# Attention in a two-layer streaming encoder: where the scores two tiles ahead stand among TensorE's work

**Trace summary.** One profiled execution on the slowest core, in us unless ns is written; L12 is line 12 of the kernel. 1 busy time (PEld: TensorE's weight loads), 2 busy tenths in 40 slices (PEclk: granted clock), 3 DMA queues, 4 the chain that ended last, 5 costly groups with the idle time before them and its releaser, 6 DMA issues.

```text
span 2998.3 us, 51939 instructions
## 1 busy us (share of the span) xinstructions
PE 2896.3 (97%) x18516; PEld 2778.7 (93%) x18516; DVE 2268.2 (76%) x3435; ACT 1222.4 (41%) x2361; POOL 1094.5 (37%) x726
## 2 busy tenths in 40 slices
PE   6999998999999999999999999999999999999997
PEld 5999996999998999999999788989989999999996
DVE  7999985777728888877888866656368788788787
ACT  4333334555416533333333754444256233332324
POOL 2333445566331334443334222111214333344332
PEclk9999998999999999999999999999999999999999
DMA  7455654121110111111111030102201111111111
GB/s 280 163 176 178 210 196 165 57 58 50 37 43 30 48 50 42 49 49 54 44 49 50 29 125 29 37 30 80 79 29 49 51 43 49 48 49 49 49 49 59
DMA packets 87017, 225.75 MB, mean 75 GB/s; under 512 B 9436, under 2 KB 41124, under 8 KB 85860
## 3 DMA queue, kind: packets, MB, share of 16 engines
q1 hardware_dynamic: 46948, 139.10, 13.8%
q10 hardware_dynamic: 39936, 84.86, 8.3%
HBM read 192.59 MB, written 31.35 MB: 75 GB/s over the span
## 4 chain that ended last, share of the span: by engine, by line
PE 78%; DVE 9%; issue 5%; ACT 4%; DMA 2%; ACTq 1%; POOL 0%; SPq 0%; DVEq 0%; POOLq 0%
PE PS L375 14%; PE PS L378 13%; PE PS L379 13%; PE PS L1754 6%; PE PS L1758 6%; PE PS L1757 6%; DVE CV L3410 4%; PE PS L999 2%; PE PS L2646 2%; PE PS L1015 2%; PE PS L505 2%; DVE PS L879 1%; PE PS L2630 1%; PE PS L1071 1%; ACT CV L3247 1%
## 5 line engine op out<-in xcount | busy, mean ns | idle before, releaser
L371 POOL TENSOR_TENSOR WL<-RAW,WH 128x1024 fp32r<-128x1024 f32 x192 | 500.6, 2607 | 1031.1 <-ACT WH L366 1031.0
L375 PE MATMUL PS<-HH,WH 128*128 128x352 f32 x2120 | 698.7, 330 | 35.0 <-issue 15.8
L379 PE MATMUL PS<-HH,WL 128*128 128x352 f32 x2120 | 685.9, 324 | 0.0
L378 PE MATMUL PS<-HL,WH 128*128 128x352 f32 x2120 | 685.3, 323 | 0.0
L375 PEld LDWEIGHTS PS<-HH,WH 128*128 128x128 f32 x2120 | 401.6, 189 | 53.4 <-issue 43.3
L378 PEld LDWEIGHTS PS<-HL,WH 128*128 128x128 f32 x2120 | 402.7, 190 | 1.5
L379 PEld LDWEIGHTS PS<-HH,WL 128*128 128x128 f32 x2120 | 402.1, 190 | 0.0
L366 ACT ACTIVATE WH<-RAW 128x1024 fp32r<-128x1024 f32 x199 | 210.4, 1057 | 456.3 <-PE PS L375 355.4
L2173 DVE SCALAR_TENSOR_TENSOR X<-PS,ADA,X 128x352 f32<-128x352 f32 (+1 forms) x704 | 319.8, 486 | 84.6 <-PE PS L379 80.3
L379 PE MATMUL PS<-FH,WL 128*128 128x352 f32 x960 | 310.7, 324 | 0.0
L375 PE MATMUL PS<-FH,WH 128*128 128x352 f32 x960 | 310.4, 323 | 0.0
(11 more groups left out here) (395 smaller groups left out, 6269.1 us busy)
## 6 DMA issues: line engine op xcount, KB each, us to landing
RAW<-ws SPq DMA_DIRECT2D x199, 512.0 KB, 3.3
ADR<-wada ACTq DMA_DIRECT2D x72, 512.0 KB, 4.7
scr<-V ACTq DMA_DIRECT2D x32, 528.0 KB, 3.0
X<-xT SPq DMA_DIRECT2D x3, 1408.0 KB, 20.7
OUTT<-scr SPq DMA_DIRECT2D x1, 4224.0 KB, 14.5
y<-X SPq DMA_DIRECT2D x6, 704.0 KB, 4.8
AD0R<-wada SPq DMA_DIRECT2D x8, 512.0 KB, 12.7
AD<-wada SPq DMA_DIRECT2D x2, 2048.0 KB, 14.7
```

Source lines behind the costliest of these rows:

```text
L371: e.tensor_tensor(WL[u][:, :], RAW[:, u, :], WH[u][:, :].bitcast(fp32), ALU.subtract).then_inc(lo_done, 1)
L375: mm = e.matmul(out, WH[w][:, c:c + 128], mh, start=first, stop=False)
L378: e.matmul(out, WH[w][:, c:c + 128], ml, start=False, stop=False)
L379: return e.matmul(out, WL[w][:, c:c + 128], mh, start=False, stop=last)
```

**Old kernel.**

| | us |
|---|---|
| median of 3 runs | 2997.74 (2997.24 to 2998.72) |
| the profiled execution, its own time | 3000.06 |
| its span, first to last instruction | 2998.3 |
| TensorE busy in the span | 2896.3 (97%) |
| VectorE busy | 2268.2 (76%) |
| ScalarE busy | 1222.4 (41%) |
| GpSimd busy | 1094.5 (37%) |

**Computes.**

```python
kv_up = (ckv_all @ p['kv_w_up']).reshape(B, past + L, MLA_HEADS, MLA_NOPE + MLA_V)
k_nope, v_all = kv_up[..., :MLA_NOPE], kv_up[..., MLA_NOPE:]
...
s = jnp.einsum('bqhn,bkhn->bhqk', qn, k_nope) + jnp.einsum('bqhr,bkr->bhqk', qp, k_pe)
s = s.astype(jnp.float32) * MLA_SCALE
allowed = k_chunk[None, :] <= (qpos // CHUNK)[:, None]
p = jax.nn.softmax(jnp.where(allowed, s, -jnp.inf), axis=-1).astype(v.dtype)
return jnp.einsum('bhqk,bkhv->bqhv', p, v)
```

**Modification.** In a step with a piece of the next head, TensorE's scores of step x + 2 move from in front of the piece to behind it. The first tile of head 4 keeps its scores in front of the V pieces. Nothing else is changed; lines from L2668 on move down by one.

```diff
             for x in range(NX):
                 h, t = divmod(x, NQ)
                 pe_weights(e, x)
-                if x + 2 < NX:
+                if (h, t) == (HALF, 0):
                     pe_score(e, x + 2)
-                if (h, t) == (HALF, 0):
                     for b in range(NV):
                         pe_v(e, 1, b)
                 if h + 1 < HEADS and t < len(KCH):
                     pe_k(e, h + 1, t)
                 if h + 1 < HEADS and t in Q_AT:
                     pe_q(e, h + 1, Q_AT[t])
+                if x + 2 < NX and (h, t) != (HALF, 0):
+                    pe_score(e, x + 2)
                 pe_ov(e, x)
```

**Estimate beforehand.** TensorE was taken to bound the attention heads, busy 276.84 of 288 us. New waits for bank 7 sum to 44.1 us in 34 waits; 3000.06 + 44.1 = 3044.2, less 2.3 to the median, gives 3041.8 us, range 3034 to 3054.

**Outcome.** Change in run time: +1.4%.

The change makes the kernel slower: a median of 3043.43 us (four runs, 3042.24 to 3045.04) against 2997.66 us of the kernel before on the same chip (four runs, 2997.24 to 2998.72). The ratio is 1.0144, interval 1.0131 to 1.0156. The forecast was 3041.8 us with a range of 3034 to 3054. The profiled execution took 3042.24 us, its span 3040.4 us at a mean granted clock of 0.989.

A forecast was written before the change was run, and what follows sets the result against it.

The forecast's parts named there:

- q1 or q2: Next head's second and third query pieces, at tiles 6 and 8: no wait, since the tile ahead has no piece.
- hand-back: From VectorE's last cast emptying bank 7 to TensorE's next piece: taken as 0.14 us, bounds 0.05 and 0.25.
- k0: Next head's first key piece, at tile 0: a new wait of 1.10 us per head, none in head 0.
- The first V piece of head 4: In head 4's first tile, it waits on q2 in bank 7, for 0.14 us.
- The last head: Head without pieces: expected to stay as it was, with no new waits.
- Waits of the outputs: Sign against the prediction: waits of the products with V (L2646) growing past the 13 of now.
- The empty bank: Rival: VectorE empties bank 7 in time, no piece waits, and the time stays 2997.7 us; chance 0.04.
- covers: TensorE's time in outputs and transposes ahead of a piece: 0.87, 0.36, 0.69, 1.02, 1.35 us for k0 to q0.
- The clock at k1: Rival: clock falls at the second key piece (tile 1) of each of seven heads, 10.5 us more, 3052.3 us; chance 0.14.
- the lone wait of 1.6 us: TensorE wait in the attention stage before the change, without a clock fall; the 1.75 us gap at k1 was likened to it.
- A: Experiment's theory for tiles 2, 4 and 6: scores lie between, so no piece waits; 2998 us, 2995 to 3002.
- the rule mended: Experiments' later rule: a piece waits only while the previous piece's casts outlast the TensorE work between the two.

The follow-up runs named there:

- The casts put first: Changed kernel with VectorE's two casts of a piece ahead of the maximum, except head 4's first tile: 3011.04 us, 1.0036 of the kernel before.
- a second bank: Changed kernel with the key pieces of tiles 0 and 2 in PSUM bank 5 instead of 7: 3012.22 us, 1.0048 of the kernel before.
- The experiment on that tile: Changed kernel with the scores again in front of the piece at tile 8 of head 6: 3044.52 us, stage 330.93 us.
- the second maximum: Changed kernel with 34 extra unused reductions, VectorE's maximum taken twice ahead of the awaited casts: 3084.45 us; the same in the kernel before: 3000.39 us.
- tiles 2, 4 and 6: Kernel before with the scores moved behind the piece at tiles 2, 4 and 6 only: 3008.18 us, 1.0022 of the kernel before.
- tiles 4 and 6: Kernel before with the scores moved behind the piece at tiles 4 and 6 only: 3002.27 us beside 2999.69 us of before.
- two other kernels: The changed kernel with key pieces of tiles 0 and 2 in bank 5 (3012.22 us), and with the maximum taken twice (3084.45 us).

**Why the prediction was right, and where it was off.**

**The mechanism** was right: no added work, VectorE's list unchanged, and so two casts behind a late maximum in front of a bank that is wanted at once. The waits stand at L375, released by the subtractions, none at q1 or q2, the longest 1.4 us as drawn where 1.6 was said, in all 32.7 us where 39 was said: a wait is drawn 0.24 us short and not 0.15, and the hand-back is shorter. The casts put first and a second bank each take back some 31 to 34 of 44 us.

**The terms.** From tile 7 to tile 7 of neighbouring heads the growth of the stage was:

| | forecast | measured |
|---|---|---|
| head 0 | 5.59 | 5.07 |
| heads 1, 2, 3, 5, 6, each | 6.69 | 6.35 to 6.41 |
| head 4 | 5.05 | 4.86 |
| last head | 0 | 2.59 |
| sum | 44.1 | 44.39 |

*The hand-back* was taken as 0.14 us. At the key pieces it measured 0.05 us (1910.09 + 0.52 to 1910.66), which was the lower bound given. Four times 0.09 less makes a full head 6.33 us, what was measured. At k0 it was 0.15 us (1906.08 + 0.52 to 1906.75), as taken.

*The first V piece of head 4* was given a wait of 0.14 us. No list shows one, 33 waits and not 34; but from the start of the outputs ahead of it (L2646 at 1985.44) to the piece (L2575 at 1987.41) it is 1.97 us, and was 1.84 before (1963.42 to 1965.26). The 0.13 us are there, too short for a gap to be drawn.

*The last head* is the step that failed: "The last head has no pieces and stays." It lost 2.6 us. The prediction followed the late scores to VectorE's maximum and casts, and let ScalarE's list "only move later". At the one place with no piece to hide it, that lateness came out at the outputs, as a wait of 1.53 us that cost some 1.15, and half clock for some three microseconds, 1.4 us, came with it. The experiment on that tile shows that the moved scores of tile 8 of head 6 cause it. Its 2.6 us and the over-sized hand-back (28 x 0.09 = 2.5 us) nearly cancel. That is luck, and makes the sum closer than its terms.

*Waits of the outputs:* the text said that more than 13 of them would make it wrong. By its words that sign was met, as was the stage that loses time in ScalarE: there are 17 now (9 and 8) against 14 (13 and one on ScalarE), leaving out one at tile 8 of the last head in both. Seven on ScalarE at tile 5, of 0.2 to 0.3 us, took the place of seven of that size at tile 6 (four of the 13, and three of 0.18 us for which the list names no releaser); the text had said that those would stay. The growth per head hardly shows the exchange. Only the long wait of the last head is a cost of its own.

**The rivals.** *The empty bank* fell: what argued against it, casts of 1.09 us against covers as short as 0.36, holds even without the late maximum. *The clock at k1* did not come in the changed kernel, at waits of 1.64 us (1.40 as drawn), and came with the second maximum, behind waits of 1.18 to 1.87 us as drawn, while 1.78 passed without. That it stayed away from the pieces of the changed kernel was thus not certain, and the prediction's reason for taking no fall, the likeness to the lone wait of 1.6 us, is not shown. The Trainium skill, page "TensorE: Matmul & The Clock Gate", section "A second HAM failure mode: psum-queue depth-cycling", tells of short idles between matmul groups that make the clock swing. The kernel with the second maximum agrees with it (mean clock 0.95 in the stage), while the changed kernel has the same pattern of idles, somewhat shorter, at 0.99.

**What the experiments' own expectations missed.** For tiles 2, 4 and 6 both theories were wrong in size, as A had tied the wait to the late maximum; the casts alone outlast a cover of 0.69 us. With the rule mended, tiles 4 and 6 came out free at the pieces.

**What to carry to other kernels.**

A buffer that is used again and again by the bound engine needs, between two uses, as much other work on that engine as it takes to empty it; here the scores in front of each piece were that work, and moving them behind it cost the chain (hand over, maximum, casts, hand back) less the cover at each use. Where work is moved on the engine that produces, the lists of the engines that consume it should be moved in the same way, or everything in line behind the moved result comes late with it: the casts on VectorE here, and the copies on ScalarE (whose list was not turned in any run). Independent pieces are best put where a wait is known to be (q2 at tile 7 gave 3.75 us of the stage), and a head or tile without such a piece is the place where lateness comes out.

**What the runs showed of the hardware.**

The granted clock held through idle stretches of 1.40 and 1.21 us in each head of the changed kernel, with work between them (1.00 over a whole head). With the second maximum it held through 1.70, 1.78 and 1.67 us in the first head, fell to half after 1.87 and 1.80 us in the second, and after 1.18 us in the third. Behind the first wait of the last head, 1.53 us, it fell in the changed kernel, and stayed full behind the same wait in two other kernels (1.54 and 1.53 us); in the kernel before it held at one of 1.65 us, which also stands in the last head. So the length of an idle stretch alone does not decide; what does was not tried. And an idle stretch of TensorE, read from the matmuls, is drawn some 0.24 us short: 1.40 where hand-overs and cover give 1.64. Over 33 waits some 8 us of lost time are then missing from the list of waits.
